# Projections of q and k: high weights times high and low x in one product of 512 columns, halves summed by VectorE

## The chip, the cores and the metric

The kernel runs on one core of a Trainium2 chip. The metric is the device time of one execution in microseconds (us). The core's engines run side by side and meet only at semaphores: PE (TensorE, the matrix unit), DVE (VectorE), ACT (ScalarE), POOL (GpSimd) and SP (SyncE, which here only issues DMAs).

## The reference

One layer of a decoder with 256 tokens and a width of 1024, all in float32. What the change touches is the part up to the rotated q and k:

```python
xn = rmsnorm(h, norm_mix_g)
z = xn @ w_in                      # 1024 x 8192: conv B, C, x | q | k | v | two gates
qh = rope(to_heads(q), positions)  # t1*cos - t2*sin, t2*cos + t1*sin over halves of a head of 64
kh = rope(to_heads(k), positions)
attn = moba_attention(qh, kh, vh)  # with 256 tokens: causal attention in one block
h = h + merged @ w_out             # merged: gated sum of a convolution branch and of attention
h = h + moe(rmsnorm(h, norm_ffn_g))# 32 experts, 4 per token, 12 MB of weights each
```

## The kernel before

**Numbers in two parts.** PE takes float32 in a reduced form (fp32r). To keep precision every weight block `w` is split in two: `w_hi`, a cast by ACT (`hi`, line 1090), and `w_lo = w - w_hi`, whose first half DVE computes (`lo_half`, line 1295) and whose second half POOL computes (line 653). The normalised, transposed x is split in the same way into `a_hi` and `a_lo` once, at the start. A projection is the sum of three products: high times high, high weights times low x, low weights times high x.

**Units.** The first part of the kernel (up to about 290 us) is a run over 44 units of 1 MB of weights: 4 units each for q (units 0 to 3), k (4 to 7), v (8 to 11), three convolution inputs, two gates, and three output projections. SP loads them into a ring of eight buffers. `w_hi` and `w_lo` have two buffers each, so `hi(n + 2)` begins when PE has finished unit n (`unit_used`). Units of q and k are kept by feature: the weights (128 x 128) are stationary and x (256 tokens) moves, for 8 chunks of the contraction times 2 halves of the columns times 3 products, 48 matmuls of 256 columns per unit (line 758). Units of v are kept by token: 24 matmuls of 512 columns (line 781).

**Banks and takers.** The result of a unit is a tile in one PSUM bank, 0, 1 or 2 in turn (`bank_of`). PE starts a tile when the last tile of that bank has been read (`taken`). For q and k, ACT copies the tile to `z_raw` (line 1103) and four times 32 partitions of it, exchanged in pairs, to `z_swap` (line 1107). DVE then rotates (`rope`): two multiplications by the cosine and the sine (line 1309) and an addition (line 1312), which signals `roped`. `z_raw` and `z_swap` (names `area_d` in the trace) have one buffer, so the copy of a unit waits for the rotation of the one before.

**Order on the queues.** Each engine executes its own list in order. For unit n, ACT has `hi(n + 2)`, then the copies of unit n. DVE has `lo_half(n + 2)`, then `rope(n)`. POOL has its half of `w_lo` of unit n + 2.

**After the units.** From 233 us on SP issues the loads of the experts' weights, 12 MB per expert, into eleven buffers of 2 MB. Each of the first loads waits for an event of the last units (attention taken, a weight block split, a unit used); the later ones wait for PE to be done with a buffer.

Of the kernel before, what the change touches and what calls it, by code (L numbers as in the profile page):

```python
# [24 lines left out]
F32R = mybir.dt.float32r  # L25
I32 = mybir.dt.int32
ALU = mybir.AluOpType
ACT = mybir.ActivationFunctionType
AX_X = mybir.AxisListType.X

P = 128
D = 1024
SEQ = 256
# [57 lines left out]
    return n - i + 2 * c_half(n) + t if name in BY_TOKEN else n  # L91


def bank_of(tile):
    return 3 if tile == N_MIX - 1 else tile % 3


def before_in_bank(tile):

    same = [i for i in range(tile) if bank_of(i) == bank_of(tile)]  # L100
    return same[-1] if same else None


# [80 lines left out]
def build(nc, x, table, norm_mix_g, w_in, conv_w, w_conv_out, w_attn_out, w_out, norm_ffn_g, router_w,  # L184
          router_b, w_gate_up, b_gate_up, w_down, b_down, norm_final_g, out):
    with ExitStack() as ctx:
# [3 lines left out]
        def sem(name):  # L190
            return ctx.enter_context(nc.semaphore(name))
# [4 lines left out]
        def at(name, offset, shape, dt=F32):  # L196
            return nc.alloc_sbuf_tensor_at(name, shape, dt, offset=offset)
# [13 lines left out]
        def in_turn(i, byte=0):  # L211

            return in_buffer(BUFFER_ORDER[i], byte)
# [6 lines left out]
        a_hi = at("a_hi", in_turn(3), [P, KC, SEQ], F32R)  # L220
        a_lo = at("a_lo", in_turn(3, 4 * UNIT), [P, KC, SEQ], F32R)
# [138 lines left out]
        flipped = sem("flipped")  # L360
        feat_ready = sem("feat_ready")
        roped = sem("roped")
        scored = sem("scored")
        max_ready = sem("max_ready")
        exp_done = sem("exp_done")
# [86 lines left out]

        def taken(tile):

            by_act = MIX_UNITS[tile][0] in BY_ACT
            count = sum((m[0] in BY_ACT) == by_act for m in MIX_UNITS[:tile + 1])
            return (taken_act if by_act else taken_dve), count

        def wait_tile(eng, n, t=0):

# [223 lines left out]
        def _(pe):  # L684
# [49 lines left out]
            def project(n):  # L734

                name, i, _ = MIX_UNITS[n]
                if name in BY_TOKEN:
                    project_tokens(n, 0)
                    project_tokens(n, 1)
                    return  # L740
                tile = tile_of(n)
                bank, last = bank_of(tile), before_in_bank(tile)
                w_parts = [w[n % AHEAD][:].rearrange("p (k n) -> p k n", k=KC) for w in (w_hi, w_lo)]
                x_parts = (a_hi, a_lo)
                pe.wait_ge(*((lo_first, 1) if n == 0 else (lo_dve, n + 1)))
                if last is not None:
                    pe.wait_ge(*taken(last))

                for k in range(KC):
                    if n == 0:  # L750
                        pe.wait_ge(x_lo_ready, k + 1)
                    if n == 0 and k == 2:
                        pe.wait_ge(lo_dve, 1)
                    if k == KC // 2:
                        pe.wait_ge(lo_pool, n + 1)
                    for m in range(2):
                        for wp, xp in ((0, 0), (0, 1), (1, 0)):
# [317 lines left out]
        def _(act):  # L1075
# [19 lines left out]

            def take(n):
                name, i, _ = MIX_UNITS[n]
                wait_tile(act, n)
                src = ps[:, bank_of(n), :].rearrange("p (m s) -> p m s", m=2)
                if name in ("q", "k"):  # L1100
                    if n >= 1:
                        act.wait_ge(roped, n)
                    act.copy(z_raw, src)
                    for a in range(4):

                        b = a ^ 1
                        last = act.copy(z_swap[32 * a:32 * a + 32, :, :], src[32 * b:32 * b + 32, :, :])
                    last.then_inc(taken_act, 1)
                else:
                    act.copy(conv[:, 2 * i:2 * i + 2, :], src).then_inc(taken_act, 1)  # L1110

# [168 lines left out]
        def _(dve):  # L1280
# [21 lines left out]
            def pairs(n):  # L1302
                return ps[:, bank_of(n), :].rearrange("p (m s) -> p m s", m=2)

            def rope(n):
                name, i, _ = MIX_UNITS[n]
                dve.wait_ge(*taken(n))
# [110 lines left out]
            for n in range(N_MIX):  # L1418
                name, i, _ = MIX_UNITS[n]
                if n == ATTN_FROM - PER_GROUP:  # L1420
                    dve.wait_ge(small_in, 16 * 4)
                    dve.tensor_tensor(r_w[:], r_w[:], g_col[:].unsqueeze(2).to_broadcast([P, KC, EXPERTS]),
                                      ALU.mult).then_inc(router_ready, 1)
                s = n - ATTN_FROM
                if name in ("conv_x", "conv_b"):
                    take(n)
                if name in ("conv_out", "attn_out", "w_out") and k_half(n) == 1:
# [198 lines left out]
```

## Time and profile before

| | us |
|---|---|
| median of 3 runs | 1207.43 (1206.84 to 1208.53) |
| the profiled execution | 1206.99 |
| its span, first to last instruction | 1205.2 |
| PE busy | 1172.8 (97%) |
| DVE, ACT, POOL busy | 355.4, 286.1, 154.8 |
| granted PE clock, mean | 0.999 of full speed |
| HBM read | 452.22 MB, 376 GB/s over the span |

Matmuls are pipelined, so the duration that is printed for one (283 ns for 256 columns) is its passage; what one adds to the time is the distance between two starts. "PE busy" therefore says little; waits, starts and the chain that ended last say more. In the 40 slices of the page (30 us each) the DMA engines are nearly full in the first two, at 34 to 73% from 60 us to 270 us, and full from 270 us on at 410 to 435 GB/s.

### The profile page before, as it was taken

The numbers are of one execution on the slowest core, as the hardware profiler recorded it, in microseconds if no ns is written. First come the engines' busy times: TensorE is split into PE (matmuls) and PEld (weight loads), VectorE is DVE, ScalarE is ACT, GpSimd is POOL, SyncE is SP. The second block draws the span as 40 slices with busy tenths as digits, with TensorE's granted clock in tenths as the row PEclk, the third lists the DMA queues.
The fourth block names the chain that finished last, engine by engine and source line by source line (L and its number), as shares of the span: only waits on it lengthen the run. The fifth ranks groups of instructions, "written<-read, shape, count | busy, mean of one in ns | idle before, by whom it ended". The sixth has DMA issues, their size and how long they took to land.

```text
span 1205.2 us, 14678 instructions
## 1 busy us (share of the span) xinstructions
PE 1172.8 (97%) x6292; PEld 593.7 (49%) x6292; DVE 355.4 (29%) x706; ACT 286.1 (24%) x454; POOL 154.8 (13%) x60
## 2 busy tenths in 40 slices
PE   9999999999999999999999999999999999999996
PEld 9988888786333333333333333334333333333332
DVE  5647932353222222222222222222222222222212
ACT  6855544533111111111111111111111111111112
POOL 4552266763000000000000000000000000000000
PEclk9999999999999999999999999999999999999999
DMA  9965345679999999999999999999999999999996
GB/s 328 298 197 157 114 147 194 235 269 410 426 429 426 404 431 433 434 428 431 431 431 434 431 433 433 427 434 430 432 433 433 432 433 429 430 435 431 428 424 251
DMA packets 55004, 453.88 MB, mean 377 GB/s; under 512 B 5424, under 2 KB 26032, under 8 KB 39728
## 3 DMA queue, kind: packets, MB, share of 16 engines
q1 hardware_dynamic: 54816, 453.02, 91.3%
q8 instruction: 29, 0.48, 0.2%
q10 hardware_dynamic: 144, 0.26, 0.1%
q14 instruction: 15, 0.12, 0.0%
HBM read 452.22 MB, written 1.05 MB: 376 GB/s over the span
## 4 chain that ended last, share of the span: by engine, by line
PE 75%; DMA 16%; DVE 4%; ACT 2%; POOL 1%; issue 1%; DVEq 0%; ACTq 0%; POOLq 0%
PE ps L969 28%; DMA weights<-in_w_gate_up 16%; PE ps L1022 16%; PE ps L781 9%; PE ps L758 8%; PE ps L911 3%; PE ps L945 2%; PE ps L930 2%; PE ps L947 2%; PE ps L940 2%; PE ps L1010 1%; POOL w_lo L653 1%; PE ps L688 1%; ACT area_a L1249 1%; DVE w_lo L1295 1%
## 5 line engine op out<-in xcount | busy, mean ns | idle before, releaser
L969 PE MATMUL ps<-weights,area_a 128*64 128x512 f32 x2048 | 459.3, 596 | 9.1 <-DMA weights<-in_w_gate_up 9.1
L969 PEld LDWEIGHTS ps<-weights,area_a 128*64 128x64 f32 x2048 | 142.7, 137 | 282.8 <-issue 259.8
L1022 PE MATMUL ps<-weights,area_a 128*64 128x512 f32 x1024 | 226.8, 595 | 8.5 <-ACT area_a L1249 6.8
L653 POOL TENSOR_TENSOR w_lo<-ring,w_hi 128x1024 fp32r<-128x1024 f32 x44 | 139.7, 3176 | 128.8 <-ACT w_hi L1090 117.5
L1540 DVE TENSOR_SCALAR area_a<-ps 128x512 f32<-128x512 f32 x32 | 22.1, 692 | 438.0 <-PE ps L969 438.0
L1022 PEld LDWEIGHTS ps<-weights,area_a 128*64 128x64 f32 x1024 | 73.6, 137 | 141.1 <-issue 130.7
L1561 DVE SCALAR_TENSOR_TENSOR y_lo<-ps,small,y_hi 128x512 fp32r<-128x512 f32 x64 | 48.1, 751 | 212.6 <-ACT y_hi L1254 182.6
L1090 ACT CAST w_hi<-ring 128x2048 fp32r<-128x2048 f32 x43 | 82.1, 1909 | 97.7 <-PE ps L781 61.8
L758 PE MATMUL ps<-a_hi,w_hi 128*128 128x256 f32 x320 | 91.8, 287 | 0.8 <-POOL w_lo L653 0.8
L758 PE MATMUL ps<-a_lo,w_hi 128*128 128x256 f32 x320 | 90.5, 283 | 0.0
L758 PE MATMUL ps<-a_hi,w_lo 128*128 128x256 f32 x320 | 90.5, 283 | 0.0
L1295 DVE TENSOR_TENSOR w_lo<-ring,w_hi 128x1024 fp32r<-128x1024 f32 x43 | 59.7, 1388 | 85.0 <-ACT w_hi L1090 84.9
L1238 ACT COPY area_a<-ps 128x512 f32<-128x512 f32 x31 | 18.2, 586 | 279.9 <-PE ps L911 279.9
L1240 ACT ACTIVATE area_a<-area_a 128x512 f32<-128x512 f32 x32 | 20.2, 630 | 211.8 <-DVE area_a L1540 211.8
L758 PEld LDWEIGHTS ps<-a_hi,w_hi 128*128 128x128 f32 x320 | 61.3, 192 | 2.7 <-issue 1.7
L1254 ACT ACTIVATE y_hi<-ps,small 128x512 fp32r<-128x512 f32 x32 | 22.0, 687 | 170.0 <-PE ps L1022 170.0
L758 PEld LDWEIGHTS ps<-a_lo,w_hi 128*128 128x128 f32 x320 | 61.4, 192 | 0.0
L758 PEld LDWEIGHTS ps<-a_hi,w_lo 128*128 128x128 f32 x320 | 61.3, 192 | 0.0
L911 PE MATMUL ps<-n_tok,tab 128*64 128x512 f32 x256 | 60.6, 592 | 0.0
L945 PE MATMUL ps<-y_hi,scat_sb 128*128 128x512 f32 x128 | 53.9, 421 | 0.9 <-ACT y_hi L1256 0.9
L947 PE MATMUL ps<-y_lo,scat_sb 128*128 128x512 f32 x128 | 50.6, 395 | 0.0
L781 PE MATMUL ps<-w_hi,a_hi 128*128 128x512 f32 x128 | 50.0, 391 | 0.2 <-DVE w_lo L1295 0.2
(158 smaller groups left out, 996.7 us busy)
## 6 DMA issues: line engine op xcount, KB each, us to landing
weights<-in_w_gate_up SPq DMA_DIRECT2D x50, 4096.0 KB, 32.4
weights<-in_w_down SPq DMA_DIRECT2D x25, 4096.0 KB, 33.8
weights<-in_w_gate_up SPq DMA_DIRECT2D x27, 2048.0 KB, 12.2
ring<-in_w_in SPq DMA_DIRECT2D x31, 1024.0 KB, 6.5
weights<-in_w_down SPq DMA_DIRECT2D x13, 2048.0 KB, 11.7
ring<-in_w_conv_out SPq DMA_DIRECT2D x4, 1024.0 KB, 5.0
ring<-in_w_attn_out SPq DMA_DIRECT2D x4, 1024.0 KB, 5.0
ring<-in_w_out SPq DMA_DIRECT2D x4, 1024.0 KB, 5.0
```

What stands on the lines that cost most here:

```text
L653: pool.tensor_tensor(w_lo[n % AHEAD][:, UNIT // 2:], ring[n % RING][:, UNIT // 2:], w_hi[n % AHEAD][:, UNIT // 2:].bitcast(F32), ALU.subtr ...
L758: mm = pe.matmul(ps[:, bank, m * COLS:(m + 1) * COLS], w_parts[wp][:, k, m * P:(m + 1) * P], x_parts[xp][:, k, :], start=(k + m + wp + xp ...
L781: mm = pe.matmul(ps[:, bank, :], x_parts[xp][:, KH * half + k, t * P:(t + 1) * P], w_parts[wp][:, k, :], start=(half + k + xp + wp == 0), ...
L911: mm = pe.matmul(ps[n * SLOTS:(n + 1) * SLOTS, XG, :], onehot[:, t, :], n_tok[:, t, n * HALF:(n + 1) * HALF], start=(t == 0), stop=(t == T ...
L930: pe.matmul(ps[h * SLOTS:(h + 1) * SLOTS, GATE + b, q * COLS:(q + 1) * COLS], pick[rows, q, :], b_gu[rows, :].rearrange("p (a h c) -> p h ...
L945: pe.matmul(ps[:, 4 + 2 * t + n, :], scat_sb[:, t, :], y_hi[:, n, :], start=False, stop=False, skip_group_check=True)
L947: return pe.matmul(ps[:, 4 + 2 * t + n, :], scat_sb[:, t, :], y_lo[:, n, :], start=False, stop=True, skip_group_check=True)
L969: mm = pe.matmul(ps[h * SLOTS:(h + 1) * SLOTS, GATE + b, :], xg_t[:, 2 * (u % 2) + r2, (u // 2) * SLOTS:(u // 2 + 1) * SLOTS], cols[:, h], ...
L1022: return pe.matmul(ps[h * SLOTS:(h + 1) * SLOTS, Y0 + n, :], act_t[:, r2, v * SLOTS:(v + 1) * SLOTS], buffer_of(it, GU_UNITS + v, turn)[:, ...
L1090: act.copy(w_hi[n % AHEAD][:], ring[n % RING][:]).then_inc(hi_done, 1)
L1295: dve.tensor_tensor(w_lo[n % AHEAD][:, 0:UNIT // 2], ring[n % RING][:, 0:UNIT // 2], w_hi[n % AHEAD][:, 0:UNIT // 2].bitcast(F32), ALU.sub ...
L1561: dve.scalar_tensor_tensor(out=y_lo[:, n, :], in0=ps[:, Y0 + n, :], scalar=w_slot[:, 0:1], in1=y_hi[:, n, :].bitcast(F32), op0=ALU.mult, o ...
```

## The change

For units 1 to 7 (`in_two`) the two products that share the high weights become one: `a_hi` and `a_lo` now lie in one tile `a_both`, and a matmul of 512 columns multiplies `w_hi` with both. Its first 256 columns of result hold high times high, the other 256 hold high times low. The product of the low weights is added to the first 256 columns. So a half of a unit fills a whole bank, and a unit two banks (0 and 1, 2 and 3, or 4 and 5, in turn). Unit 0 stays as it was.

The two halves of a bank have to be summed. A new step on DVE, `add_parts(n)`, does this with one reduction over both banks into `z_raw`; it waits for the unit (`unit_used`) and for the rotation of unit n - 1 (`roped`), and stands in DVE's list ahead of `lo_half(n + 2)`. It is now what frees the banks (`taken_dve`). ACT no longer copies the tile to `z_raw`; its four copies to `z_swap` read `z_raw` (in SBUF) and signal `swapped`, for which the rotation waits.

```diff
 def bank_of(tile):
-    return 3 if tile == N_MIX - 1 else tile % 3
+    return 2 * (tile % 3) if in_two(tile) else 3 if tile == N_MIX - 1 else tile % 3
...
+        if in_two(n):
+            pe.matmul(ps[:, bank + m, :], w_parts[0][:, k, m * P:(m + 1) * P], a_both[:, :, k, :],
+                      start=(k == 0), stop=(k == KC - 1), skip_group_check=True)
+            mm = pe.matmul(ps[:, bank + m, 0:SEQ], w_parts[1][:, k, m * P:(m + 1) * P], a_hi[:, k, :],
+                           start=False, stop=(k == KC - 1), skip_group_check=True)
+            continue
...
 def take(n):                                  # ACT
-    wait_tile(act, n)
-    src = ps[:, bank_of(n), :]...
+    if in_two(n):
+        act.wait_ge(*taken(n))
+        src = z_raw
...
-    if n >= 1:
-        act.wait_ge(roped, n)
-    act.copy(z_raw, src)
+    if not in_two(n):
+        act.copy(z_raw, src)
...
+def add_parts(n):                             # DVE
+    wait_tile(dve, n)
+    dve.wait_ge(roped, n)
+    two = ps[:, bank_of(n):bank_of(n) + 2, :]
+    dve.tensor_reduce(z_raw, two.rearrange("p m (h s) -> p m s h", h=2), AX_X, ALU.add).then_inc(taken_dve, 1)
```

`before_in_bank` now compares sets of banks. By it tile 8, the first of v, which lies in bank 2, has unit 7 (banks 2 and 3) ahead of it; before, it had unit 5.

PE's list where unit 7 ends and unit 8 (v, line 781) begins, before, with what each instruction waits for:

```order
387 L758 MATMUL ps<-a_lo_64,w_hi1_58 128x256
388 L758 MATMUL ps<-a_hi_63,w_lo1_60 128x256
389 L781 MATMUL ps<-w_hi0_57,a_hi_63 128x512 [waits taken_act,lo_dve]
390 L781 MATMUL ps<-w_lo0_59,a_hi_63 128x512
391 L781 MATMUL ps<-w_hi0_57,a_lo_64 128x512
```

The same place now (lines 770 and 772 are the new pair, 799 is v; `a_both` is x in both parts):

```order
267 L770 MATMUL ps<-a_both_63,w_hi1_58 128x512
268 L772 MATMUL ps<-a_both_63,w_lo1_60 128x256
269 L799 MATMUL ps<-w_hi0_57,a_both_63 128x512 [waits taken_dve,lo_dve]
270 L799 MATMUL ps<-w_lo0_59,a_both_63 128x512
271 L799 MATMUL ps<-w_hi0_57,a_both_63 128x512 x2
```

Units of q and k have a third fewer matmuls, and v's first tile waits for DVE's count of tiles, where it waited for ACT's of unit 5.

DVE's list from the split for unit 8 to the end of unit 7, before:

```order
37 L1295 TENSOR_TENSOR w_lo0_59<-ring0_49,w_hi0_57 128x1024 [waits hi_done]
38 L1309 TENSOR_TENSOR area_d_65<-area_d_65,tab_72 128x512 [waits taken_act]
39 L1309 TENSOR_TENSOR area_d_65<-area_d_65,tab_72 128x512
40 L1312 TENSOR_TENSOR area_a_74<-area_d_65 128x512 [waits dve_done]
```

The same stretch now (1316 is the split, 1337 and 1340 the rotation, 1331 the new sum):

```order
42 L1331 TENSOR_REDUCE area_d_64<-ps 128x512 [waits roped,unit_used]
43 L1316 TENSOR_TENSOR w_lo0_59<-ring0_49,w_hi0_57 128x1024 [waits hi_done]
44 L1337 TENSOR_TENSOR area_d_64<-area_d_64,tab_71 128x512 [waits swapped]
45 L1337 TENSOR_TENSOR area_d_64<-area_d_64,tab_71 128x512
46 L1340 TENSOR_TENSOR area_a_73<-area_d_64 128x512 [waits dve_done]
47 L1331 TENSOR_REDUCE area_d_64<-ps 128x512 [waits roped,unit_used]
48 L1316 TENSOR_TENSOR w_lo1_60<-ring1_50,w_hi1_58 128x1024 [waits hi_done]
```

The sum of unit 7 (row 47) stands behind the whole rotation of unit 6, and the split for unit 9 behind the sum.

ACT's list at unit 6, before:

```order
28 L1090 CAST w_hi0_57<-ring0_49 128x2048 [waits unit_used,slot_in0]
29 L1103 COPY area_d_65<-ps 128x512 [waits roped,unit_used]
30 L1107 COPY area_d_65<-ps 32x512 x4
```

and now:

```order
28 L1108 CAST w_hi0_57<-ring0_49 128x2048 [waits unit_used,slot_in0]
29 L1128 COPY area_d_64<-area_d_64 32x512 [waits taken_dve]
30 L1128 COPY area_d_64<-area_d_64 32x512 x3
```

One copy is gone, and the exchange waits for DVE's sum, no longer for PE and the rotation.

## Rows read from the trace of the kernel before

**Rows 1.** Chain of waits, 10 to 90 us: start us, us, what.
```profile
14.90 43.55 PE ps L758 x360
...
63.46 1.67 DVE area_d L1309 x2
...
66.18 3.35 DVE w_lo L1295
...
69.57 11.17 PE ps L781 x48
```

**Rows 2.** PE's instructions from 58.0 us, and around 69 us: start us, us, what.
```profile
58.04 0.28 PE L758 MATMUL ps<-a_lo,w_hi 128*128 128x256 f32 x1
58.16 0.28 PE L758 MATMUL ps<-a_hi,w_lo 128*128 128x256 f32 x1
58.28 0.40 PE L781 MATMUL ps<-w_hi,a_hi 128*128 128x512 f32 x1
58.51 0.40 PE L781 MATMUL ps<-w_lo,a_hi 128*128 128x512 f32 x1
...
68.96 0.39 PE L781 MATMUL ps<-w_hi,a_lo 128*128 128x512 f32 x1
69.57 0.50 PE L781 MATMUL ps<-w_hi,a_hi 128*128 128x512 f32 x1 [0.23 <-DVE w_lo L1295]
```

**Rows 3.** DVE's instructions of units 0 and 1.
```profile
20.14 3.43 DVE L1295 TENSOR_TENSOR w_lo<-ring,w_hi 128x1024 fp32r<-128x1024 f32 x1 [3.33 <-ACT w_hi L1090]
23.49 1.28 DVE L1309 TENSOR_TENSOR area_d<-area_d,tab 128x512 f32<-128x512 f32 x2
24.80 0.69 DVE L1312 TENSOR_TENSOR q_feat<-area_d 128x512 f32<-128x512 f32 x1
25.81 1.23 DVE L1295 TENSOR_TENSOR w_lo<-ring,w_hi 128x1024 fp32r<-128x1024 f32 x1 [0.31 <-ACT w_hi L1090]
```

**Rows 4.** POOL's instruction of the same time.
```profile
20.08 2.40 POOL L653 TENSOR_TENSOR w_lo<-ring,w_hi 128x1024 fp32r<-128x1024 f32 x1 [1.01 <-ACT w_hi L1090]
```

**Rows 5.** ACT's instructions of unit 1.
```profile
23.86 1.91 ACT L1090 CAST w_hi<-ring 128x2048 fp32r<-128x2048 f32 x1 [1.01 <-PE ps L758]
25.80 0.59 ACT L1103 COPY area_d<-ps 128x512 f32<-128x512 f32 x1
26.40 2.34 ACT L1107 COPY area_d<-ps 32x512 f32<-32x512 f32 x4
```

**Rows 6.** Groups by line and shape, 0 to 280 us: busy us, mean ns | idle before.
```profile
L1372 DVE TENSOR_REDUCE rows<-ps 128x2 f32<-128x512 f32 x8 | 5.4, 680 | 0.0
L1372 DVE TENSOR_REDUCE rows<-ps 128x2 f32<-128x256 f32 x8 | 3.4, 424 | 0.3
L1128 ACT CAST b_hi<-ps 128x512 fp32r<-128x512 f32 x4 | 2.1, 583 | 0.0
L1191 ACT CAST b_hi<-area_b 128x512 fp32r<-128x512 f32 x4 | 2.5, 615 | 0.0
```

**Rows 7.** DVE and then POOL from 88 us.
```profile
88.20 1.02 DVE L1372 TENSOR_REDUCE rows<-ps 128x2 f32<-128x256 f32 x2
89.26 1.75 DVE L1375 TENSOR_SCALAR rows<-rows 128x4 f32<-128x4 f32 x1
...
88.57 2.40 POOL L653 TENSOR_TENSOR w_lo<-ring,w_hi 128x1024 fp32r<-128x1024 f32 x1 [2.31 <-ACT w_hi L1090]
```

**Rows 8.** SP's first expert load; windows (PE, PEld, DVE, ACT, POOL busy, PEclk, DMA share, GB/s).
```profile
233.16 0.45 SPq L556 DMA_DIRECT2D weights<-in_w_gate_up  x1
...
250.00:255.00 5.00, 5.00 (x24) 4.14 (x23) 3.17 (x4) 1.92 (x1) 2.99 (x2) 1.00 0.25 105
300.00:600.00 300.00, 296.15 (x1492) 114.43 (x1490) 64.63 (x148) 42.24 (x77) 0.00 (x0) 1.00 1.00 427
```

**Rows 9.** PE's last matmul, then a window in which PE is idle.
```profile
1196.75 0.39 PE L947 MATMUL ps<-y_lo,scat_sb 128*128 128x512 f32 x1
...
1201.00:1202.00 1.00, 0.00 (x0) 0.00 (x0) 0.00 (x0) 0.00 (x0) 0.00 (x0) 0.89 1.04 397
```

More of the change, by code:

```diff
@@ L91, in tile_of, with in_two, banks_of @@
     return n - i + 2 * c_half(n) + t if name in BY_TOKEN else n
+def in_two(n):
+    return 1 <= n < 2 * PER_GROUP
 def bank_of(tile):
-    return 3 if tile == N_MIX - 1 else tile % 3
+    return 2 * (tile % 3) if in_two(tile) else 3 if tile == N_MIX - 1 else tile % 3
+def banks_of(tile):
+    return range(bank_of(tile), bank_of(tile) + 1 + in_two(tile))
 def before_in_bank(tile):
-    same = [i for i in range(tile) if bank_of(i) == bank_of(tile)]
+    same = [i for i in range(tile) if set(banks_of(i)) & set(banks_of(tile))]
     return same[-1] if same else None
@@ L219, in build @@
         b_lo = at("b_lo", in_turn(9, 4 * UNIT), [P, KC, SEQ], F32R)
-        a_hi = at("a_hi", in_turn(3), [P, KC, SEQ], F32R)
-        a_lo = at("a_lo", in_turn(3, 4 * UNIT), [P, KC, SEQ], F32R)
+        a_both = at("a_both", in_turn(3), [P, 2, KC, SEQ], F32R)
+        a_hi, a_lo = a_both[:, 0, :, :], a_both[:, 1, :, :]
         AREA_D = 4 * (4 * SEQ + 12 * P)
@@ L362, in build @@
         roped = sem("roped")
+        swapped = sem("swapped")
         scored = sem("scored")
@@ L453, in taken, with by_act @@
         def taken(tile):
-            by_act = MIX_UNITS[tile][0] in BY_ACT
-            count = sum((m[0] in BY_ACT) == by_act for m in MIX_UNITS[:tile + 1])
-            return (taken_act if by_act else taken_dve), count
+            def by_act(i):
+                return MIX_UNITS[i][0] in BY_ACT and not in_two(i)
+            count = sum(by_act(i) == by_act(tile) for i in range(tile + 1))
+            return (taken_act if by_act(tile) else taken_dve), count
         def wait_tile(eng, n, t=0):
@@ L1097, in take @@
                 name, i, _ = MIX_UNITS[n]
-                wait_tile(act, n)
-                src = ps[:, bank_of(n), :].rearrange("p (m s) -> p m s", m=2)
+                if in_two(n):
+                    act.wait_ge(*taken(n))
+                    src = z_raw
+                else:
+                    wait_tile(act, n)
+                    src = ps[:, bank_of(n), :].rearrange("p (m s) -> p m s", m=2)
                 if name in ("q", "k"):
-                    if n >= 1:
-                        act.wait_ge(roped, n)
-                    act.copy(z_raw, src)
+                    if not in_two(n):
+                        act.copy(z_raw, src)
                     for a in range(4):
@@ L1107, in take @@
                         last = act.copy(z_swap[32 * a:32 * a + 32, :, :], src[32 * b:32 * b + 32, :, :])
-                    last.then_inc(taken_act, 1)
+                    last.then_inc(swapped if in_two(n) else taken_act, 1)
                 else:
@@ L1303, in pairs @@
                 return ps[:, bank_of(n), :].rearrange("p (m s) -> p m s", m=2)
+            def add_parts(n):
[3 more added lines that the diff above has]
+                dve.tensor_reduce(z_raw, two.rearrange("p m (h s) -> p m s h", h=2), AX_X, ALU.add).then_inc(taken_dve, 1)
             def rope(n):
                 name, i, _ = MIX_UNITS[n]
-                dve.wait_ge(*taken(n))
+                dve.wait_ge(*((swapped, n) if in_two(n) else taken(n)))
                 for t, name2 in ((z_raw, "cos"), (z_swap, "sin")):
@@ L1424, in _ @@
                 s = n - ATTN_FROM
+                if in_two(n):
+                    add_parts(n)
                 if name in ("conv_x", "conv_b"):
```

## The prediction

> **What bounds the kernel now.** I read the slices of the page first, then the chain of waits, then the single instructions of PE, DVE, ACT and POOL around the q and k units, and last the DMA windows.
>
> The chain shows PE alone in the q and k units: 360 matmuls of line 758 from 14.90 to 58.45 us without a piece of another engine between them [rows 1]. Behind them comes a short detour over ACT and DVE (rotation of unit 7, then the split for unit 10), and PE goes on at 69.57 [rows 1]. Without that detour the matmul of 69.57 would have started one distance after 68.96, at 69.19 [rows 2]: the detour costs 0.38 us.
>
> From the end of the first part on the DMA engines set the pace: the first expert load is issued at 233.16, the engines are a quarter busy in the stretch from 250 to 255 us, since the loads wait for events of the units, and between 300 and 600 us they are full at 427 GB/s [rows 8]. The stream of weights is of fixed size, so the end moves with its beginning, and its beginning moves with the units. A microsecond in the q and k units should be a microsecond at the end.
>
> **What PE gains.** Distance between starts: 0.12 us for 256 columns, 0.23 us for 512 (58.28 to 58.51) [rows 2]. A pair of products is 0.24 us before and 0.23 now. A unit has 16 pairs and 16 single products: from 48 x 0.12 = 5.76 us to 16 x (0.23 + 0.12) = 5.60 us. Seven units: 1.1 us. So fewer matmuls do not mean a third less work; the columns are the same.
>
> The Trainium skill ("TensorE: Matmul & The Clock Gate", section "Back-to-back issue gap") gives warm matmuls a distance of N / 2.4 + 2.5 ns, an estimate of 215.8 ns for 512 columns and 109.2 ns for 256. The rows have 230 and 120. By the page 112 pairs would gain 0.3 us in place of 1.1; neither decides the result below.
>
> **What the chain of z_raw costs.** `z_raw` has one buffer. The sum of unit n waits for the rotation of unit n - 1, the exchange for the sum, the rotation for the exchange. One turn of this circle:
> - the sum, which no row shows. Reductions out of PSUM take 424 ns for 256 elements and 680 ns for 512 [rows 6], 1.0 ns per element and 0.17 us fixed; for 1024 elements 424 + 3 x 256 = 1192 ns. Bounds: 0.68 us if the 512 results set the time, and 2.38 us if reading pairs 256 apart halves the rate. I take 1.19, since the row that is nearest counts elements read, not written.
> - the four exchanging copies: 2.34 us out of PSUM [rows 5]. They now read SBUF. The pair of ACT casts of 512 elements differs by 615 to 583 ns [rows 6], so 4 x 0.615 = 2.46 us if SBUF is dearer here too, 2.34 if not. I take 2.45.
> - the rotation: 1.28 + 0.69 = 1.97 us where POOL is not at work [rows 3].
> - joins: four, of 0.03 to 0.05 us (23.49 + 1.28 to 24.80 is 0.03; 23.86 + 1.91 to 25.81 is 0.04), 0.16 us together [rows 3, 5].
>
> Sum: 1.19 + 2.45 + 1.97 + 0.16 = 5.77 us per turn. That is longer than PE's 5.60 per unit. And the chain begins late: the rotation of unit 0 ends at 24.80 + 0.69 = 25.49 us [rows 3], held up by the split before it, which took 3.43 us because POOL had begun 0.06 us earlier [rows 3, 4], while unit 1 is finished at about 23.6. So every sum finds its unit ready and the circle never waits for PE.
>
> Before, the same circle ran copy 0.59, exchange 2.34, rotation 1.97 and joins, 5.1 us, inside PE's 5.76, and nobody waited for it: each tile had a bank to itself and the next two tiles had others.
>
> **Where PE meets it.** Inside q and k PE needs the sum of unit n - 3, which is long done. Tile 8 of v lies in bank 2 and needs the sum of unit 7. That sum starts 6 turns after 25.49: 25.49 + 6 x 5.77 + 0.05 = 60.16, ends at 61.35, and PE starts at 61.42. Before, it started at 58.28 [rows 2]. The delay is 3.14 us, and PE's 1.1 us are lost in it whole: PE ends unit 7 earlier and idles for it.
>
> DVE's other work in that stretch, the split for unit n + 2, now stands behind the sum, so POOL begins first and DVE's share takes up to 3.43 us, as at 20.14 [rows 3, 4]. With hi done 1.95 us after a unit, POOL 2.40, DVE 1.1, it is ready about 5.5 us after the end of unit n, just when PE has finished unit n + 1. This can push PE's units from 5.60 to about 5.77 us; unit 7 then ends at 17.9 + 7 x 5.77 = 58.3, still before 60.16, so it costs nothing of its own. It leaves PE idle for about 3 to 4 us.
>
> **What comes back.** The detour of 0.38 us goes: the rotation of unit 7 ends near 66, as before, but unit 8 now ends at about 67, so the split for unit 10 no longer waits behind it. From there the lists are as before and everything moves together.
>
> ACT's copy of 0.59 us per unit is gone; ACT waits for the sum in any case, so this is worth nothing. The SP queue moves nothing.
>
> Sum: + 3.14 - 0.38 = + 2.76 us on the profiled execution of 1206.99, which gives 1209.75. The median of the runs shown is 0.44 higher, so the median to expect is 1210.2. Own range of this case, from the bounds of the copies (six exchanges, - 0.7) and of a reduction 0.1 us off either way (seven sums, 0.7 each way): 1208.8 to 1211.6.
>
> **Rivals.**
> 1. The circle does not bind. If the reduction costs 0.68 us the turn is 5.26, under PE's 5.60. Then the sum of unit 7 starts when the unit is done, at 17.9 + 7 x 5.60 + 0.16 = 57.3, and tile 8 starts 0.8 us later at 58.1: 0.2 us earlier than now, and 0.38 us of detour less, together - 0.6 us: 1206.9. This is the other side. It takes over once a turn is below 5.27, a reduction of 0.7 us or less. For it speaks only that half as many results are written; against it both reduction rows, whose result is 2 elements. Chance 0.10.
> 2. The reduction is much dearer, 2.38 us: seven times 1.19 more, 8.3 us: 1218.5. No row has an inner run of two elements. Chance 0.10, with a middle at 1.6 us, + 2.9, 1213.
> 3. POOL gets in. A DVE instruction on SBUF waits for a POOL subtraction that is under way (3.43 against 1.23 us [rows 3], and the small tensor_scalar of 1.75 us that ends with POOL's 90.97 [rows 7]). If POOL slips in between the multiplications and the addition of a rotation, that turn is 2.4 us longer. POOL is released 1.95 us after a unit, the addition starts about 1.3 to 1.6 us after it by the turn above; it takes a turn 0.1 us longer over all seven units for the two to meet at the end. One or two such meetings: + 2.4 to + 4.8, 1212.6 to 1215. Chance 0.10.
> 4. PE's clock falls in the idle stretch of 3 to 4 us. After its last matmul, which ended at 1197.14, PE idled, and the window from 1201 to 1202 us is the first whose granted clock is below full speed (2.4 GHz), at 0.89 [rows 9]: the fall towards half (1.2 GHz) came after 4 us or more, a longer gap. If it fell, unit 8 with 24 matmuls at twice 0.23 us would lose up to 5.5 us: 1215.7. Chance 0.06.
> 5. The delay is swallowed before the expert stream, by slack that the chain does not show: 1207.4 or a little above. Against it: the engines that stand in the chain behind unit 8 are released by PE, so they move with it. Chance 0.06.
>
> The sum reads PSUM; in the forecast it does not wait for POOL, and the reductions from 88.20 to 89.22 beside POOL's work from 88.57 were not held [rows 7]. Were it held, six sums would wait 2.4 us each, and the time would be about 1224.
> The Trainium skill ("SBUF — State Buffer", section "Who interferes with whom") says that a tensor_reduce never contends with GpSimd on this chip, while a tensor_tensor with both inputs in SBUF does. By that rule, the trace agrees, and I give the held sum 0.02.
>
> **How the numbers follow.** Forecast 0.56, rivals as above. The time predicted is the forecast's, 1210.2. A measurement of this kernel can tell about 0.2%, 2.4 us, from no change, so "same" reaches to 1209.8, close below the forecast. Of the forecast's chance I put 0.18 under that line (the cheaper copies, a slightly cheaper reduction) and 0.38 above. Same: 0.18 + 0.10 + 0.06 and a remainder make 0.35. Faster by 2.4 us would need more than PE's whole gain of 1.1 and the detour together: 0.02. Slower: 0.63. The range that holds 8 in 10 leaves out rival 4, the held sum and the far halves of 2 and 3, 0.18 together: 1206.8 to 1214.0.
>
> **What would show it.** In the profile after: seven reductions, by my price 1.19 us each; each starting right behind the addition of the rotation before, not behind PE; distances of 5.8 us between them. A gap on PE of 3 to 4 us ahead of the first v matmul, released by the reduction, near 61.4 us. Exchanging copies of 0.61 us. Splits on DVE of up to 3.4 us in these units. No wait for the split for unit 10. The first expert load 2.8 us later than 233.16. The prediction is wrong if the reductions start when PE ends a unit (rival 1), if rotations show stretches of 2.4 us more (rival 3), or if the delay at unit 8 and that at the first expert load differ.

## The result and the profile after

The changed kernel takes 1212.15 us (median of 6 runs, 1211.78 to 1213.51), the kernel before 1207.51 in the same job (6 runs, 1206.84 to 1208.53): 4.64 us more, ratio 1.004 with an interval of 1.003 to 1.0051. It is slower, by 0.4%. Forecast were 1210.2 us and, as the likeliest outcome, slower; the time lies in the range given, above the forecast's own range (1208.8 to 1211.6). The profiled execution is one of 1211.90 us with a span of 1210.0 and a mean granted clock of 0.996 (before: 0.999). The first part of its page, busy us by engine:

```profile
PE 1174.6 (97%) x6180; PEld 588.7 (49%) x6180; DVE 365.8 (30%) x713; ACT 283.0 (23%) x447; POOL 148.4 (12%) x60
```

DVE has 10 us more work (8.6 are the sums, the rest splits beside POOL), ACT 3 less (seven copies of 0.59 gone, 28 others 0.04 dearer). That alone would tell nothing of the end; the chain does.

The chain of waits of the kernel after, from 19.88 us (start us, us, what), where one piece of PE stood in [rows 1]:

```profile
19.88 3.43 DVE w_lo L1316
23.31 1.22 DVE area_d L1337 x2
24.55 0.70 DVE q_feat L1340
25.35 1.24 DVE area_d L1331
26.61 0.62 ACT area_d L1128
...
28.50 0.63 ACT area_d L1128
29.15 1.31 DVE area_d L1337 x2
30.48 0.70 DVE q_feat L1340
31.28 1.24 DVE area_d L1331
...
60.90 1.24 DVE area_d L1331
62.27 24.34 PE ps L799 x96
```

PE is not in the chain of units 1 to 7 any more. It is the circle of `z_raw`: sum (L1331), four exchanging copies on ACT (L1128), the rotation's two multiplications (L1337) and its addition (L1340), then the next sum. From 25.35 to 60.90 it turns six times, 5.925 us each. The first turn, piece by piece: the sum with its join 1.26 (to 26.61), the copies 2.54 (to 29.15), the multiplications 1.33, the addition with its join 0.80.

The groups of instructions of the kernel after, 15 to 70 us (busy us, mean ns | idle before):

```profile
L1128 ACT COPY area_d<-area_d 32x512 f32<-32x512 f32 x28 | 17.3, 618 | 10.2 <-DVE area_d L1331 9.9
L1331 DVE TENSOR_REDUCE area_d<-ps 128x512 f32<-128x1024 f32 x7 | 8.6, 1225 | 0.7
```

Seven sums of 1.225 us and 28 copies of 0.618: the prices forecast were 1.19 and 0.61.

PE, DVE and POOL of the kernel after around the end of unit 7 (start us, us, engine, line, what [idle before <- releaser]), to be held against [rows 2]:

```profile
58.09 0.28 PE L772 MATMUL ps<-a_both,w_lo 128*128 128x256 f32 x1
62.27 0.77 PE L799 MATMUL ps<-w_hi,a_both 128*128 128x512 f32 x1 [3.90 <-DVE area_d L1331]
62.83 0.63 PE L799 MATMUL ps<-w_lo,a_both 128*128 128x512 f32 x1
63.26 1.05 PE L799 MATMUL ps<-w_hi,a_both 128*128 128x512 f32 x2
...
60.09 0.69 DVE L1340 TENSOR_TENSOR area_a<-area_d 128x512 f32<-128x512 f32 x1
60.90 1.23 DVE L1331 TENSOR_REDUCE area_d<-ps 128x512 f32<-128x1024 f32 x1
...
31.27 2.40 POOL L665 TENSOR_TENSOR w_lo<-ring,w_hi 128x1024 fp32r<-128x1024 f32 x1 [3.40 <-ACT w_hi L1108]
```

The unit is finished at 58.37, and PE waits until the sum of 60.90 is done: v's first tile starts at 62.27, 3.99 us later than before. (Counted from PE's first matmul of unit 0, which came at 14.64 here and at 14.90 before, it is 4.25 us later.) The first matmul behind the wait takes 0.77 us instead of 0.40, and from 62.83 to 63.26 the distance is 0.43 us where [rows 2] have 0.23. The windows say why (busy us of PE, PEld, DVE, ACT, POOL, then the granted clock, DMA share, GB/s):

```profile
59.00:60.00 1.00, 0.00 (x0) 0.00 (x0) 1.00 (x2) 1.00 (x1) 0.00 (x0) 1.00 0.40 119
60.00:61.00 1.00, 0.00 (x0) 0.00 (x0) 0.85 (x3) 0.65 (x1) 0.27 (x1) 0.69 0.84 197
61.00:62.00 1.00, 0.00 (x0) 0.00 (x0) 1.00 (x1) 0.00 (x0) 1.00 (x1) 0.50 1.04 341
...
66.00:67.00 1.00, 1.00 (x4) 0.81 (x3) 0.99 (x2) 0.00 (x0) 0.00 (x0) 0.50 0.85 212
67.00:68.00 1.00, 1.00 (x5) 0.77 (x5) 0.04 (x1) 0.00 (x0) 0.00 (x0) 0.90 1.00 339
```

With PE idle the granted clock goes from full speed (2.4 GHz) to half (1.2 GHz) at about 60.4 (0.69 is 0.38 us at full and 0.62 at half), 2.0 us after the last matmul, and comes back at about 67.2. Of PE's work 4.9 us run at half speed; at full speed they would have taken 2.45 less.

The first expert load on SP:

```profile
239.00 0.45 SPq L568 DMA_DIRECT2D weights<-in_w_gate_up  x1
```

It stands 5.84 us behind that of [rows 8]: 3.99 at the first tile of v, 2.4 from the clock, and 0.4 back from the detour at unit 10, which is gone as forecast (the chain holds one piece of 96 matmuls of L799 from 62.27). These make 6.0; 0.2 are not accounted for. From the first load to the end it is 971.0 us, before it was 972.0. The end of the program, PE's last matmul and the last store of the result on ACT's queue (after, to be held against [rows 9]), then the same store of the kernel before:

```profile
1202.24 0.40 PE L965 MATMUL ps<-y_lo,scat_sb 128*128 128x512 f32 x1
1205.67 0.38 ACTq L1295 DMA_DIRECT2D out_hidden<-area_a  x1
...
1200.18 0.38 ACTq L1274 DMA_DIRECT2D out_hidden<-area_a  x1
```

The last matmul comes 5.49 us later than before, nearly all of the 5.84 at the load. From the issue of the last store to the end of the span it is 4.33 us, before it was 5.02: 0.7 of the missing microsecond lie in the store of the result.

### The profile page after: what moved, and what is told of

The parts are those of the page before. It is cut to its first block, busy times and chain, and to the rows that moved or that the text cites. A ratio compares the mean times of both kernels' runs of the same rounds, so it can differ in the third digit from the quotient of the medians.

```text
span 1210.0 us, 14454 instructions
## 1 busy us (share of the span) xinstructions
PE 1174.6 (97%) x6180; PEld 588.7 (49%) x6180; DVE 365.8 (30%) x713; ACT 283.0 (23%) x447; POOL 148.4 (12%) x60
## 4 chain that ended last, share of the span: by engine, by line
PE 72%; DMA 17%; DVE 6%; ACT 3%; POOL 1%; issue 1%; DVEq 0%; SPq 0%; ACTq 0%
PE ps L987 28%; DMA weights<-in_w_gate_up 16%; PE ps L1040 16%; PE ps L799 10%; PE ps L776 4%; PE ps L929 3%; PE ps L963 2%; PE ps L965 2%; PE ps L948 2%; PE ps L958 2%; PE ps L1028 1%; ACT area_d L1128 1%; POOL w_lo L665 1%; DVE area_d L1337 1%; DVE area_d L1331 1%
## 5 line engine op out<-in xcount | busy, mean ns | idle before, releaser
L665 POOL TENSOR_TENSOR w_lo<-ring,w_hi 128x1024 fp32r<-128x1024 f32 x44 | 133.2, 3029 | 141.1 <-ACT w_hi L1108 130.1
L1316 DVE TENSOR_TENSOR w_lo<-ring,w_hi 128x1024 fp32r<-128x1024 f32 x43 | 64.6, 1502 | 89.6 <-ACT w_hi L1108 89.5
L799 PE MATMUL ps<-w_hi,a_both 128*128 128x512 f32 x256 | 81.4, 397 | 3.9 <-DVE area_d L1331 3.9
L776 PE MATMUL ps<-a_both,w_hi 128*128 128x256 f32 x416 | 76.5, 286 | 0.8 <-POOL w_lo L665 0.8
L776 PEld LDWEIGHTS ps<-a_both,w_hi 128*128 128x128 f32 x416 | 64.7, 192 | 2.7 <-issue 1.7
L776 PE MATMUL ps<-a_both,w_lo 128*128 128x256 f32 x208 | 58.8, 283 | 0.0
L799 PEld LDWEIGHTS ps<-w_hi,a_both 128*128 128x128 f32 x256 | 49.2, 192 | 14.6 <-issue 4.2
L799 PE MATMUL ps<-w_lo,a_both 128*128 128x512 f32 x128 | 50.8, 397 | 0.0
L770 PE MATMUL ps<-a_both,w_hi 128*128 128x512 f32 x112 | 40.1, 401 | 0.1
```

What stands on the lines that cost most here:

```text
L665: pool.tensor_tensor(w_lo[n % AHEAD][:, UNIT // 2:], ring[n % RING][:, UNIT // 2:], w_hi[n % AHEAD][:, UNIT // 2:].bitcast(F32), ALU.subtr ...
L770: pe.matmul(ps[:, bank + m, :], w_parts[0][:, k, m * P:(m + 1) * P], a_both[:, :, k, :], start=(k == 0), stop=(k == KC - 1), skip_group_ch ...
L776: mm = pe.matmul(ps[:, bank, m * COLS:(m + 1) * COLS], w_parts[wp][:, k, m * P:(m + 1) * P], x_parts[xp][:, k, :], start=(k + m + wp + xp ...
L799: mm = pe.matmul(ps[:, bank, :], x_parts[xp][:, KH * half + k, t * P:(t + 1) * P], w_parts[wp][:, k, :], start=(half + k + xp + wp == 0), ...
L1316: dve.tensor_tensor(w_lo[n % AHEAD][:, 0:UNIT // 2], ring[n % RING][:, 0:UNIT // 2], w_hi[n % AHEAD][:, 0:UNIT // 2].bitcast(F32), ALU.sub ...
```

## The experiments

My theory after the result: the circle makes v's first tile late, as forecast; on top comes the clock that falls in the wait. Rivals: v's first tile is late for another reason (fused matmuls slower than thought, POOL in the rotations); the clock is a symptom that costs nothing; and, for the end, the delay does not pass 1:1 through the expert stream. Each of the 11 runs below was measured beside the kernel before on the same chip; medians of the kernel before in the jobs were 1207.23, 1206.63 and 1206.79.

What each profiled execution shows, in us. "Unit 8" is the start of v's first matmul, "load" that of the first expert load, "stage" the span less the load. "To last matmul" and "last store to end" are parts of the stage: from the load to the start of PE's last matmul, and from the issue of the last store to the end of the span (between them lie 3.43 us, within 0.01, in every execution).

| kernel | unit 8 | load | load - unit 8 | span | stage | to last matmul | last store to end | clock in unit 8 |
|---|---|---|---|---|---|---|---|---|
| before | 58.28 | 233.16 | 174.88 | 1205.2 | 972.0 | 963.6 | 5.02 | full |
| before_again | 57.92 | 232.80 | 174.88 | 1204.5 | 971.7 | 963.2 | 5.07 | full |
| after | 62.27 | 239.00 | 176.73 | 1210.0 | 971.0 | 963.2 | 4.33 | half for 4.9 us |
| after_again | 63.13 | 239.99 | 176.86 | 1211.8 | 971.8 | 964.0 | 4.35 | half for 5.2 us |
| e1_bank6 | 58.25 | 233.91 | 175.66 | 1205.5 | 971.6 | 963.8 | 4.37 | full |
| e4_only7 | 61.29 | 235.71 | 174.42 | 1207.3 | 971.6 | 963.1 | 5.06 | full |
| e2_busy | 64.04 | 240.97 | 176.93 | 1213.9 | 972.9 | 963.7 | 5.76 | full |
| e2b_busy | 62.07 | 236.52 | 174.45 | 1211.2 | 974.7 | 965.2 | 6.01 | full |
| e2c_busy | 62.06 | 236.56 | 174.50 | 1210.1 | 973.5 | 964.1 | 6.00 | full |
| e7_delay16 | 62.56 | 240.58 | 178.02 | 1213.4 | 972.8 | 963.6 | 5.77 | full |
| e8_delay | 61.89 | 236.35 | 174.46 | 1209.8 | 973.5 | 963.8 | 6.19 | full |
| e3_nosum | 56.77 | 231.62 | 174.85 | 1205.3 | 973.7 | 965.2 | 5.05 | full |
| e6_twice | 71.04 | 248.22 | 177.18 | 1220.8 | 972.6 | 964.8 | 4.35 | half for 6.0 us |

**e1_bank6: take the wait away.** v's first tile goes to bank 6, which is free by then.

```diff
 def bank_of(tile):
+    if tile == 2 * PER_GROUP:
+        return 6
...
-                if half == 0:
+                if half == 0 and tile != 2 * PER_GROUP:
                     pe.wait_ge(*((exp_done, PAIRS) if last is None else taken(last)))
```

> The changed kernel, with v's first tile moved from bank 2 to bank 6, which nothing uses then, so that it no longer waits for the sum of unit 7. If that wait and what follows it (idle PE, lower clock) is the whole loss, PE goes on at about 58.3 us with no gap, and the time is between the kernel before and 1 us more: 1207.5 to 1208.5. The reason for the 1 us: the rotation of unit 7 still ends at 66.7 us, and the split for unit 10 stands behind it. If the loss has another source, such as slower units or the later splits, the time stays over 1210.

Measured: 1208.22 against 1207.23, ratio 1.0008 (0.9998 to 1.0017). PE and DVE of this kernel around 58 us, then PE at unit 10:

```profile
57.98 0.28 PE L774 MATMUL ps<-a_both,w_lo 128*128 128x256 f32 x1
58.25 0.50 PE L801 MATMUL ps<-w_hi,a_both 128*128 128x512 f32 x1
...
60.78 1.23 DVE L1333 TENSOR_REDUCE area_d<-ps 128x512 f32<-128x1024 f32 x1
...
70.34 0.50 PE L801 MATMUL ps<-w_hi,a_both 128*128 128x512 f32 x1 [0.42 <-DVE w_lo L1318]
```

The sum is as late as in the changed kernel (60.78), the circle turns as slowly, and PE goes on at 58.25 with the full clock. So the loss lies in this one wait and what follows it, not in the fused products or the circle as such. What is left is a longer detour at unit 10: its split (66.86, 3.42 us) stands behind the late rotation, unit 10 starts at 70.34 against 69.57. The load is 0.75 us late, as much as that.

**e4_only7: one fused unit instead of seven.** Only unit 7 is fused; the six others are as before, their circle with ACT's copy.

```diff
 def in_two(n):
-    return 1 <= n < 2 * PER_GROUP
+    return n == 2 * PER_GROUP - 1
```

> Only unit 7 is made in two banks; units 1 to 6 are as before. By the theory of the turns that add up (six turns of 5.8 us against PE's 5.6 to 5.8), most of the delay is there from the start: the rotation of unit 6 ends 1.6 us after unit 7, so the sum begins then and v's first tile starts at 61.4 us, 3.1 us later than before. Time 1209.8 to 1212, depending on whether the clock falls in a gap of 3 us. By a theory in which the delay grows with every changed unit, one unit costs a seventh: about 1208.1.

Measured: 1212.11 (1209.15 to 1213.07) against 1207.23, ratio 1.0045 (1.0028 to 1.0062). The profiled execution is the one of 1209.15. DVE, PE and a window of it:

```profile
57.43 1.66 DVE L1339 TENSOR_TENSOR area_d<-area_d,tab 128x512 f32<-128x512 f32 x2 [1.75 <-ACT area_d L1130]
59.12 0.69 DVE L1342 TENSOR_TENSOR area_a<-area_d 128x512 f32<-128x512 f32 x1
59.92 1.23 DVE L1333 TENSOR_REDUCE area_d<-ps 128x512 f32<-128x1024 f32 x1
...
57.79 0.28 PE L772 MATMUL ps<-a_both,w_lo 128*128 128x256 f32 x1
61.29 0.47 PE L799 MATMUL ps<-w_hi,a_both 128*128 128x512 f32 x1 [3.22 <-DVE area_d L1333]
61.60 0.40 PE L799 MATMUL ps<-w_lo,a_both 128*128 128x512 f32 x1
...
60.00:61.00 1.00, 0.00 (x0) 0.00 (x0) 1.00 (x1) 0.06 (x1) 0.87 (x1) 1.00 0.89 221
```

One fused unit keeps nearly the whole delay: 3.01 us at unit 8 against 3.99 with seven. The reason is in the rows: even when the circle keeps up, the rotation of unit 6 ends at 59.81, 1.7 us after unit 7 is finished at 58.07, and the sum may not write `z_raw` before. Copies in the old place did not matter to PE, since v's tile did not wait for them. So the six turns add about 1 us, and 3 us come from letting v's first tile wait for a sum that waits for a rotation. My forecast of the start (6 turns behind 25.49) came within 0.85 us of it and hid that a faster circle would have saved little.

This execution also kept the full clock in a wait of 3.22 us (distance 0.23 from 61.60), and has the mean clock 0.998. The three other runs took 1211.81 to 1213.07 with 0.996 to 0.997, the value of the changed kernel, whose profile shows the fall. Their records don't show where it fell; that it was the same wait is likely, not shown.

**e6_twice: make the circle dearer.** Each sum is issued twice.

```diff
+                dve.tensor_reduce(z_swap, two.rearrange("p m (h s) -> p m s h", h=2), AX_X, ALU.add)
                 dve.tensor_reduce(z_raw, two.rearrange("p m (h s) -> p m s h", h=2), AX_X, ALU.add).then_inc(taken_dve, 1)
```

> The changed kernel with each sum done twice (first into z_swap, which the exchange overwrites anyway). By the theory of the circle of sum, exchange and rotation, each of seven sums adds about 1.15 us and PE cannot hide any of it, so v's first tile starts 8 us later, at 70 us, and the distance of two sums is 7.1 us: 1220. If the sum is covered for all units but the last, it is 1.15 us: 1213.3.

Measured: 1222.17 against 1206.63, ratio 1.0127 (1.0111 to 1.0142), 2.2 us above the 1220 expected. The end of the chain of waits of this kernel, and PE there:

```profile
61.50 1.23 DVE area_d L1331
62.72 1.14 DVE area_d L1332
...
68.54 1.23 DVE area_d L1331
69.77 1.14 DVE area_d L1332
71.04 24.81 PE ps L799 x96
...
71.04 0.76 PE L799 MATMUL ps<-w_hi,a_both 128*128 128x512 f32 x1 [7.55 <-DVE area_d L1332]
```

A turn is 7.05 us (one of 7.47), 1.13 longer, and unit 8 starts 8.77 later than after: six turns, the last sum's own 1.14, 0.42 of the long turn and 0.49 at the start of the chain. Every microsecond on the circle comes out at v's first tile. The clock falls here too, 3.3 us after the last matmul (63.49), though the wait is 7.55 us long.

**e2_busy, e2b_busy, e2c_busy: keep PE at work in the wait.** Small matmuls into an unused bank, ahead of the wait for the sum. In e2_busy there were 11 of them and the condition held for a second place too, ahead of unit 9 (2.46 us each time), so its time isn't a clean comparison. e2b_busy and e2c_busy are one and the same kernel with 16 of them in the one place (the profile has two records for each, 32 in all).

```diff
+                if n == 2 * PER_GROUP and t == 0:
+                    for _ in range(16):
+                        pe.matmul(ps[:, 7, 0:P], tb("ident"), tb("ident"), start=True, stop=True)
                 if half == 0:
                     pe.wait_ge(*((exp_done, PAIRS) if last is None else taken(last)))
```

> The changed kernel, with 11 matmuls of 128 columns on the identity, into bank 7 which nobody reads then, right ahead of the wait for the sum of unit 7. They fill the 3.9 us of PE's gap and leave the wait as it is. If the clock is what lies between my sum (+ 2.8 us) and the result (+ 4.6), the granted clock stays at 1.00 from 60 to 68 us, unit 8 takes 5.6 us in place of 8.1, and the time is 1209.5 to 1210. If the clock has no share in it, it stays at 1212.

> As the run with the 11 fillers, which stood in two places by mistake (2.4 us each, the second in nobody's gap): now 16 fillers (3.6 us by that run's rows) once, in the gap ahead of v's first tile. They end before the sum of unit 7 does. If the clock is the rest of the loss: granted clock 1.00 throughout, unit 8 in 5.7 us, and 1209.5 to 1210. If not, 1212.

> The changed kernel with 16 fillers in the gap, once more. In its first profile the clock stayed up and the first expert load came 2.5 us earlier than in the changed kernel, yet the end did not. If that was scatter of the expert stage, it is now 1.5 to 3 us faster than the changed kernel of the same job: 1209.5 to 1211. If an early first load is worth nothing, it is as slow again.

Measured: e2_busy 1214.54 against 1207.23, 1.0062 (1.0045 to 1.0079); e2b_busy 1212.39 against 1206.63, 1.0044 (1.003 to 1.0057); e2c_busy 1211.64 against 1206.79, 1.0038 (1.0025 to 1.0052). None of them reached the 1209.5 to 1211 that was expected if the clock is the rest of the loss. PE of e2b_busy, and a window:

```profile
57.88 0.28 PE L772 MATMUL ps<-a_both,w_lo 128*128 128x256 f32 x1
58.25 3.84 PE L795 MATMUL ps<-tab 128*128 128x128 f32 x32
62.07 0.50 PE L802 MATMUL ps<-w_hi,a_both 128*128 128x512 f32 x1
...
61.00:62.00 1.00, 1.00 (x10) 0.89 (x8) 1.00 (x2) 0.00 (x0) 1.00 (x1) 1.00 1.01 323
```

Unit 8 starts 0.2 us earlier than after, the clock stays full, and from there to the first load it is 174.45 and 174.50 us against 176.73 and 176.86: the clock costs 2.3 to 2.4 us there, as the half of 4.9 us says. e2b_busy, whose job did not hold the changed kernel, left open what that is at the end; e2c_busy ran beside it:

**after_again: the changed kernel unaltered, in that job.**

> The changed kernel once more, on the same chip as the three that follow. Before, it was 4.6 us slower at the end but 5.8 us late at the first expert load. If the stage behind the first load is of fixed length and only scatters, repeated runs give + 4 to + 6 us. A second profile shows whether the 3.9 us gap and the half clock are there each time.

Measured: 1213.58 (1212.49 to 1214.58) against 1206.79, 1.0055 (1.0041 to 1.0069): 6.8 us slower this time, more than the 4 to 6 expected. PE of it, then ACT:

```profile
58.90 0.28 PE L772 MATMUL ps<-a_both,w_lo 128*128 128x256 f32 x1
63.13 0.76 PE L799 MATMUL ps<-w_hi,a_both 128*128 128x512 f32 x1 [3.95 <-DVE area_d L1331]
...
18.67 1.91 ACT L1108 CAST w_hi<-ring 128x2048 fp32r<-128x2048 f32 x1 [2.56 <-DMA ring<-in_w_in]
```

The same wait, and again the fall (61 to 62 us has a clock of 0.74, then 0.50 until 68). Part of the 6.8 stood there before the circle began: in this execution ACT's cast of 18.67 waited for its weights (in the profile after it began at 17.84), and the circle handed these 0.8 us on to v's first tile. Of the 3.43 us between its load and that of e2c_busy, 1.07 are this late start and 2.36 the clock. At the end e2c_busy is 1.9 us faster than it; its last store takes 1.65 us longer, and their intervals against the kernel before overlap, so 1.9 is less sure than the 2.4 at the load.

**e7_delay16 and e8_delay: the kernel before with the delay alone.** The same small matmuls ahead of v's first tile in the kernel before, 16 of them, 3.6 us. In e7_delay16 they came twice again (units 8 and 9), e8_delay has them once:

```diff
+                if n == 2 * PER_GROUP and t == 0:
+                    for _ in range(16):
+                        pe.matmul(ps[:, 7, 0:P], tb("ident"), tb("ident"), start=True, stop=True)
```

> The kernel before, with 16 matmuls of 128 columns on the identity ahead of v's first tile, which delay all that follows by about 5.7 us with PE busy. It measures how much of a delay there reaches the end. All of it: 1213.2. If the stream of the experts' weights swallows a part (the changed kernel is 5.8 us late at the first expert load and 4.6 us at the end): about 1212.

> The kernel before with the same 16 fillers ahead of v's first tile: a delay of 3.6 us with PE busy and nothing else changed; less 0.4 us for the detour of unit 10, which it covers. If a delay there reaches the end whole: + 3.2 us, about 1210.3, the same as with the fillers in the changed kernel's gap. If the expert stage takes a part or adds one, it differs.

Measured: e7_delay16 1215.10 against 1207.23, 1.007 (1.0054 to 1.0087), load at 240.58. e8_delay 1211.56 against 1206.79, 1.0039 (1.0025 to 1.0053). PE's first matmul of unit 8 and its last of all in e8_delay:

```profile
61.89 0.47 PE L784 MATMUL ps<-w_hi,a_hi 128*128 128x512 f32 x1
...
1200.17 0.40 PE L950 MATMUL ps<-y_lo,scat_sb 128*128 128x512 f32 x1
```

e8_delay and e2c_busy agree at unit 8 (61.89, 62.06), at the load (236.35, 236.56) and at the end (1211.56, 1211.64). The changed kernel with its clock held up is the kernel before with PE stopped for 3.6 us: nothing else of the change is seen at the end. But the delay did not come out as it went in: 3.2 us at the load (3.6 against before_again of the same job) are 4.8 at the end. Up to the last matmul it is nearly as it went in, 3.42 us behind [rows 9]; 1.2 us more lie between the issue of the last store and the end, 6.19 us where the kernel before has 5.02.

**e3_nosum: the fused products without the sum.** The sum is left out, ACT copies the first halves out of the banks as before (the product with low x is thus never added), and v's first tile goes to bank 6. What stays is PE's part of the change.

```diff
-                if in_two(n):
-                    add_parts(n)
```

> PE's part of the change alone: the pairs of products in two banks, but the sum on DVE left out (the product with low x is not added), ACT's copies as in the kernel before, and v's first tile in bank 6. It tells what the fused product gives when DVE has no more to do than before. By distances of 0.23 and 0.12 us, 5.6 us per unit and 1.1 us less in seven units; with the detour of unit 10 as before: 1206.2. If the fused product gains nothing even then, 1207.3.

Measured: 1206.65 against 1206.63, ratio 0.9999 (0.999 to 1.0008). PE at the start of unit 8:

```profile
56.65 0.28 PE L774 MATMUL ps<-a_both,w_lo 128*128 128x256 f32 x1
56.77 0.39 PE L801 MATMUL ps<-w_hi,a_both 128*128 128x512 f32 x1
```

A unit takes 5.60 us in the mean of the seven (5.55 from unit 3 on), v begins 1.5 us earlier than before and the first load stands 1.5 us earlier (231.62); 0.25 of this was there at unit 0, which began at 14.65 against 14.90. At the end nothing of it is there: the stage from load to end is 973.7 us, 1.6 longer, and it is lost ahead of the last matmul (1196.83, before 1196.75). PE waits there for weights of the experts for 10.5 us in all, where the two executions of the kernel before have 9.1 and 8.6.

**before_again: the kernel before once more, for that stage.**

> The kernel before, for a second profile of it: the first expert load near 233.2 us, and the time from there to the end near 972.0 us. How far these two move from one execution to the next is the scatter that every single profile here carries: I expect 1 us for each.

Measured: 1206.24, load at 232.80, stage 971.7. Two executions of the kernel before differ by 0.3 us in the stage, two of the changed kernel by 0.8, two of the one with small matmuls by 1.1; over all kernels it goes from 971.0 to 974.7. Their order does not follow the delay: e3_nosum, the earliest, has 973.7, and the changed kernel, among the latest, 971.0. The two parts of the stage in the table take the differences apart. Up to the last matmul the stage goes from 963.1 to 965.2, and executions of one kernel differ by as much as 1.1. The store at the end goes with the kernel: 4.33 to 4.37 us in the four executions with seven sums and no small matmuls, 5.02 to 5.07 in before, before_again, e4_only7 and e3_nosum, 5.76 to 6.19 in the five with small matmuls.

## Why the prediction was right, and where it was wrong

- **The circle and its place: right.** Seven sums, each directly behind the addition of the rotation before, PE's wait ahead of v's first tile and released by the sum. e1_bank6 takes the wait away and the loss with it, e6_twice lengthens the circle and v's tile follows.
- **Its size: 0.15 us a turn too small.** 5.925 against 5.77. Over the forecast's pieces: sum 1.23 for 1.19, copies 2.51 for 2.45, rotation 1.98 for 1.97, joins 0.20 for 0.16. Six turns: 0.9 us. PE's start, 61.42 forecast, was 62.27. The price of a reduction by elements read held (1.23 for 1024).
- **"Inside q and k it costs nothing, and the delay is six turns": incomplete.** e4_only7 shows that 3 of the 4 us are there with a single fused unit. The forecast did not look at what the last sum waits for when the circle isn't late.
- **PE's gain of 1.1 us: not there in the changed kernel.** From 17.59 to 58.21 a unit takes 5.80 us, not 5.60. At the starts of units small waits stand for the split, which DVE begins behind the sum while POOL is at work (the longest is 52.05 to 52.45 instead of 0.12, where the weight load stands 0.44 us for L1316). The prediction said "up to about 5.77" and that it costs nothing of its own; so it is. Without the sum (e3_nosum) it is 5.60.
- **The detour of 0.38 us went**, as forecast. In e1_bank6 it stayed and grew.
- **The step that failed: the sum + 3.14 - 0.38 takes the idle stretch of PE ("about 3 to 4 us") at its length and at nothing more.** It did cost more: the clock fell in it, and 4.9 us of unit 8 at half speed are 2.4 us. I had this as rival 4 with a chance of 0.06, by a single row (fall 4 us or more after the last matmul, [rows 9]) read as if it were always so. In the waits ahead of v the runs have falls 2.0, 2.3 and 3.3 us after the last matmul, and one wait of 3.22 us without a fall. Behind the last matmul of the program, where I had read it, the fall comes 2.0 us after it in e8_delay and 4.6 in the kernel before: I had the longest of 13. And it was priced wrongly: up to 5.5 us for the whole unit at half speed, where it came back after 4.9 us. It also isn't an alternative to the forecast but comes on top of it, so its price belonged in the forecast's own sum, with the bounds 0 and 5.5 us, and not in a case beside it.
- **"A microsecond in the units is a microsecond at the end": right up to the first load, and within a scatter of 2.1 us up to the last matmul.** The difference between unit 8 and the load is 174.4 to 174.9 us in the seven executions with the full clock and nothing added behind unit 8, other than e1_bank6 (before, before_again and e3_nosum have the detour of 0.4 in it), and 175.66 in e1_bank6, where it is longer. From the load on, executions differ by up to 3.7 us, where I had counted on none; up to 1.9 of it is the store at the end. The prediction named the test itself (delay at unit 8 and at the load must be equal): they are 3.99 and 5.84, and the difference is the clock less the detour.
- **"From the end of the first part on the DMA engines set the pace": not for the first 626 us of the stream.** The DMA engines are full, but PE waits for no weights there (from 70 to 626 us behind the first load) in any of the 13 executions. The load that the kernel before issues 607.77 us behind the first comes at 607.73 to 607.85 in eleven others, the earliest and the late ones alike, and at 608.11 in e6_twice: a delay at the first load is carried that far whole. Only behind that does PE wait for weights, 8.6 to 10.5 us in all, and there the executions part.
- **The total.** At the load + 5.84 against + 2.76: the turn and the later join 0.85, the clock 2.4. At the end + 4.64 (medians), since the stage was 1.0 us shorter in the profiled execution. The predicted time missed by 1.9 us; without the stage it would have missed by 3.1. That it lies so near, and the time inside the range, is in part luck: the sum left out the clock, and the shorter store at the end, 0.7 us, which it left out too, went the other way. In the job of after_again the difference was 6.8 us.
- **The rivals.** 1 (the circle doesn't bind): no, 5.925 is above PE's 5.80. 2 (reduction much dearer): no, 1.23. 3 (POOL gets in): no rotation in the circle is longer than 2.0 us. 5 (swallowed): no, the load shows the delay in full.
- **The sum is not held by POOL.** POOL starts at 31.27, the sum of 31.28 takes 1.22, as the others do, while the split of 19.88 beside POOL took 3.43. The Trainium skill ("SBUF — State Buffer", section "Who interferes with whom") says that tensor_reduce does not contend with GpSimd; by that rule, the trace agrees.

**What stays open.** First, why the last store takes 4.3, 5.0 or 5.8 to 6.2 us to the end of the program. Repeated executions of one kernel agree within 0.05 us, so it belongs to the kernel and is not chance; what in the kernel does it isn't shown. Second, why the time from the first load to the last matmul goes from 963.1 to 965.2 us. It parts only where PE has caught up with the stream, from 626 us behind the first load on; e2b_busy is the first to wait and has, with e3_nosum, the most waiting for weights (10.5 us) and the longest time. From 300 to 1100 us the windows show the same rate for all (430 or 431 GB/s, DMA share 1.00), and one part in 431 is 1.9 us over the 800, so a difference in rate of the size in question would not be seen. The two executions of the kernel with small matmuls differ by 1.1 us there, so one profile each does not tell a property of the kernel from chance. Because of both, a microsecond won or lost ahead of the stream can't be promised at the end, and no version came out faster than the kernel before: e1_bank6 equals it, and e3_nosum, which leaves out the sum, bounds what the fused product could bring at 1.5 us at the load and nothing measured at the end.

## What to carry to other kernels

When an operation that frees a PSUM bank moves to another engine, ask what the *last* of them waits for when everything else is on time: here a sum that shares its target with a rotation still running, and that alone was 3 of 4 us. Where a change leaves PE idle for microseconds in mid-program, put the clock into the sum as a term: the matmuls behind the wait ran at half speed for 5 us here, which is 2.4 us lost on top of the wait. And before a product is made quicker, look where the next tile goes: a free bank for one tile (e1_bank6) gave back all that could be measured. Last, hold two executions against each other at several marks (first load, last matmul, last store) and not at the end alone: a delay here passed the stream nearly whole, while a store that nobody had changed on purpose added or took up to 1.2 us behind it.

## What the runs showed that I had not expected

- In a wait ahead of v the clock fell 2.0 us after the last matmul, in others 2.3 and 3.3 us, and in one execution of e4_only7 a wait of 3.22 us left it full. At the end of the program it fell 2.0 to 4.6 us after the last matmul in the 13 executions, and 4.6 and 3.9 in the two of the kernel before. The times of e4_only7's runs fit this (1209.15 with 0.998 of mean clock, 1211.8 to 1213.1 with 0.996 to 0.997), though only the first has a trace.
- A reduction of 1024 elements a partition out of PSUM into 512, with an inner run of two that lie 256 apart, costs 1.23 us, 0.03 above the line through 424 and 680 ns of [rows 6]; the second one of the same data, directly behind the first, 1.14.
- ACT's copies of 32x512 out of SBUF take 0.618 us, those out of PSUM 0.578 in the same kernel.
- With the same loads in the same order, it took 963.1 to 965.2 us from the first expert load to the last matmul, and nearly all of this difference arose in the last third. The store of the result behind it took 4.33 to 6.19 us, the same within 0.05 us whenever a kernel was run again.
